# Forming the LayerNorm's channel sums from high and low parts in an encoder layer on one core

## The edit

The sum to be multiplied by ones is split: ScalarE copies it to `ln_high` in fp32r, VectorE subtracts that from the sum into `ln_low`, also fp32r, and TensorE multiplies both by an fp32r copy of the ones and accumulates them. The ones are copied by ScalarE at piece 13. The new tiles lie over tiles that are no longer in use. TensorE's sums move from pieces 16 and 26 to pieces 17 and 27, VectorE's centring from pieces 17-20 to 18-21, and ScalarE's logarithm from piece 28 to 29.

```diff
@@ -246,6 +246,10 @@
             ("ada", [P, 2, D], F32), ("acc", [P, D], F32), ("sg", [P, S], F32), ("u", [P, S + TAPS - 1], F32),
             ("masks_late", [P, len(HALVES), P // 2], F32), ("keys", [P, 2, HALF], F32), ("late_taps", [P, S], F32), ("late_next", [P, 2, S], F32)])
         ln_sum_, ln_sum_sq, ln_sq = sg, u[:, 0:S], ada
+        before = 2 * S + 3 * S + 5 * S + 4 * S + 4 * S + S + 2 * D + D + S + S + TAPS - 1 + 7 * 64 + 2 * HALF
+        _, ones_r, _, ln_high, ln_low = group([
+            ("before_ones_r", [P, before + HALF], F32), ("ones_r", [P, P], F32R), ("before_ln_high", [P, HALF - P], F32),
+            ("ln_high", [P, S], F32R), ("ln_low", [P, S], F32R)])
 
         wo_hi, wo_lo, x1, xs, tail_tmp = group([
             ("wo_hi", [P, N_OUT - WS, D], F32R), ("wo_lo", [P, N_OUT - WS, D], F32R), ("x1", [P, TT, D], F32),
@@ -327,6 +331,8 @@
         ln_pe = sem("ln_pe")
         ln_dve = sem("ln_dve")
         ln_act = sem("ln_act")
+        ln_high_ready = sem("ln_high_ready")
+        ln_low_ready = sem("ln_low_ready")
         ggb_pe = sem("ggb_pe")
         ggb_ready = sem("ggb_ready")
         tail_ss = sem("tail_ss")
@@ -1107,6 +1113,12 @@
 
             def ln_step(piece):
 
+                if piece == 13:
+                    act.activation(ones_r[:, :], ones[:, :], ACT.Copy).then_inc(ln_high_ready, 1)
+                if piece in (14, 25):
+                    act.wait_ge(ln_added, (CT - 1) * (1 if piece == 14 else 2))
+                    act.activation(ln_high[:, :], (ln_sum_ if piece == 14 else ln_sum_sq)[:, :], ACT.Copy
+                                   ).then_inc(ln_high_ready, 1)
                 if 20 <= piece < 24:
                     t = piece - 20
                     act.wait_ge(ln_dve, t + 1)
@@ -1115,7 +1127,7 @@
                     if t >= 2:
                         act.wait_ge(ln_added, CT - 1 + t - 1)
                     act.activation(ln_sq[:, t % 2, :], y4[:, t, :], ACT.Square).then_inc(ln_act, 1)
-                if piece == 28:
+                if piece == 29:
                     act.wait_ge(ln_pe, 2)
                     act.activation(pair[2][:, :], pair[2][:, :], ACT.Ln, scale=1.0 / (CT * P), bias=EPS).then_inc(ln_act, 1)
                     act.wait_ge(ln_act, CT + 1)
@@ -1623,10 +1635,14 @@
                     ln_sum(piece // 4)
                 if piece == 13:
                     ln_sum(3)
-                if 17 <= piece < 21:
-                    if piece == 17:
+                if piece in (15, 26):
+                    dve.wait_ge(ln_high_ready, 2 if piece == 15 else 3)
+                    dve.tensor_tensor(ln_low[:, :], (ln_sum_ if piece == 15 else ln_sum_sq)[:, :], ln_high[:, :],
+                                      ALU.subtract).then_inc(ln_low_ready, 1)
+                if 18 <= piece < 22:
+                    if piece == 18:
                         dve.wait_ge(ln_pe, 1)
-                    centre(piece - 17)
+                    centre(piece - 18)
                 if 22 <= piece < 25:
                     add_square(piece - 21)
             def split_head(n):
@@ -2069,20 +2085,23 @@
                         i_ = pe.transpose(dst[:, cols(i % 4)], on[:, i, :], ident[:, :])
                 i_.then_inc(pe_slots, 1)
 
-            def channel_sums(dst, src):
+            def channel_sums(dst):
                 for half in range(2):
                     cols = slice(half * HALF, (half + 1) * HALF)
-                    i_ = pe.matmul(dst[:, cols], ones[:, :], src[:, cols], start=True, stop=True)
+                    for part in (ln_high, ln_low):
+                        i_ = pe.matmul(dst[:, cols], ones_r[:, :], part[:, cols], start=part is ln_high,
+                                       stop=part is ln_low)
                 i_.then_inc(ln_pe, 1)
 
             def ln_step(piece):
-                if piece == 16:
-                    pe.wait_ge(ln_added, CT - 1)
-                    channel_sums(pair[2], ln_sum_[:, :])
-                if piece == 26:
-                    pe.wait_ge(ln_added, 2 * (CT - 1))
+                if piece == 17:
+                    pe.wait_ge(ln_high_ready, 2)
+                    pe.wait_ge(ln_low_ready, 1)
+                    channel_sums(pair[2])
+                if piece == 27:
+                    pe.wait_ge(ln_low_ready, 2)
                     pe.wait_ge(ln_dve, CT)
-                    channel_sums(pair[2], ln_sum_sq[:, :])
+                    channel_sums(pair[2])
             for period in range(5):
                 for piece in range(0 if period else 16, 40 if period < 4 else 32):
                     c, kt = divmod(piece, KT)
```

## The program it belongs to

```python
def layer_norm(x, g, b):
    xf = x.astype(jnp.float32)
    mu = jnp.mean(xf, axis=-1, keepdims=True)
    var = jnp.mean(jnp.square(xf - mu), axis=-1, keepdims=True)
    y = (xf - mu) * lax.rsqrt(var + EPS)
    return (y * g.astype(jnp.float32) + b.astype(jnp.float32)).astype(x.dtype)

def conformer_conv(val, gate, w, b, ln_g, ln_b):
    u = val * jax.nn.sigmoid(gate)
    y = lax.conv_general_dilated(u, w[:, None, :], ...) + b   # causal, depthwise, width 31
    return jax.nn.silu(layer_norm(y, ln_g, ln_b))
```

## Where the time went without the edit

| What | Value |
|---|---|
| median of 3 runs | 1134.15 us |
| the profiled execution's own time | 1134.64 us |
| its span, first to last instruction | 1132.8 us |
| TensorE (PE) busy | 1094.3 us, 97% |
| VectorE (DVE) busy | 819.0 us, 72% |
| GpSimd (POOL) busy | 742.9 us, 66% |
| ScalarE (ACT) busy | 486.8 us, 43% |
| mean granted clock of TensorE | 0.997 of full speed |
| chain that ended last | PE 93%, DVE 2%, ACT 1%, others 1% or less each |

### One profiled run, no edit

One profiled execution on the slowest core, in us unless ns is written; L12 is line 12 of the kernel. 1 busy time (PEld: TensorE's weight loads), 2 busy tenths in 40 slices (PEclk: granted clock), 3 DMA queues, 4 the chain that ended last, 5 costly groups with the idle time before them and its releaser, 6 DMA issues.

```text
span 1132.8 us, 14601 instructions
## 1 busy us (share of the span) xinstructions
PE 1094.3 (97%) x5172; PEld 910.0 (80%) x5172; DVE 819.0 (72%) x1177; ACT 486.8 (43%) x779; POOL 742.9 (66%) x648
## 2 busy tenths in 40 slices
PE   2899999999999999999999999999999999999996
PEld 1788888888887888878888888888888888888885
DVE  5976979978998655678776766666666666666658
ACT  5665565564642714344333333333333333332324
POOL 4179665683754640317978786868686869696976
PEclk9999999999999999999999999999999999999998
DMA  9644333332301161202322222212221222222225
GB/s 326 197 138 137 98 111 93 94 101 87 103 28 38 56 242 75 94 19 75 93 75 66 71 70 64 74 60 75 63 76 57 80 60 72 68 66 73 64 76 242
DMA packets 102376, 106.43 MB, mean 94 GB/s; under 512 B 4413, under 2 KB 82466, under 8 KB 102306
## 3 DMA queue, kind: packets, MB, share of 16 engines
q1 hardware_dynamic: 100848, 101.20, 28.5%
q10 hardware_dynamic: 1458, 4.31, 0.9%
HBM read 97.11 MB, written 8.39 MB: 93 GB/s over the span
## 4 chain that ended last, share of the span: by engine, by line
PE 93%; DVE 2%; ACT 1%; SPq 1%; issue 1%; DMA 1%; DVEq 0%; ACTq 0%
PE pair L2214 34%; PE pair L2012 23%; PE pair L2234 17%; PE pair L2120 7%; PE pair L2048 2%; PE pair L2257 2%; PE pair L2177 1%; PE pair L1975 1%; DMA x<-in_x 1%; SPq L536 1%; DVE acc L1368 1%; PE pair L2062 1%; PE pair L2043 1%; PE pair L1936 1%; PE pair L1924 1%
## 5 line engine op out<-in xcount | busy, mean ns | idle before, releaser
L1798 DVE TENSOR_TENSOR yt<-yt,pair 128x512 f32<-128x512 f32 x264 | 176.1, 683 | 34.7 <-PE pair L2234 34.7
L1489 DVE SCALAR_TENSOR_TENSOR pair<-u,conv_w_col,pair 128x512 f32<-128x512 f32 x208 | 140.6, 746 | 2.6 <-ACT pair L1093 1.4
L827 POOL TENSOR_TENSOR raw_r<-raw,w_hi 128x512 fp32r<-128x512 f32 x68 | 96.2, 1415 | 65.3 <-ACT w_hi L1224 65.3
L739 POOL TENSOR_TENSOR acc<-acc,ada 128x256 f32<-128x256 f32 x112 | 89.1, 827 | 58.8 <-ACT ada L1035 57.9
L2234 PE MATMUL pair<-w_hi,op_hi 128*128 128x512 f32 x280 | 109.2, 390 | 0.0
L2234 PE MATMUL pair<-w_hi,op_lo 128*128 128x512 f32 x280 | 109.1, 390 | 0.0
L2234 PE MATMUL pair<-w_lo,op_hi 128*128 128x512 f32 x280 | 109.0, 389 | 0.0
L836 POOL TENSOR_TENSOR w_lo<-w_lo_f,w_hi 128x512 fp32r<-128x512 f32 x70 | 95.1, 1359 | 0.0
L2214 PE MATMUL pair<-t_lo,w_hi 128*128 128x512 f32 x240 | 93.7, 391 | 0.0
L2214 PE MATMUL pair<-t_hi,w_hi 128*128 128x512 f32 x240 | 93.4, 389 | 0.0
L727 POOL TENSOR_TENSOR w_lo<-raw,w_hi 128x256 fp32r<-128x256 f32 x84 | 62.6, 777 | 25.8 <-ACT w_hi L991 25.7
(11 more groups left out here) (330 smaller groups left out, 2944.5 us busy)
## 6 DMA issues: line engine op xcount, KB each, us to landing
ada<-in_w_ada SPq DMA_DIRECT2D x48, 512.0 KB, 3.9
raw<-in_w_ffn_in SPq DMA_DIRECT2D x56, 256.0 KB, 2.9
raw<-in_w_in SPq DMA_DIRECT2D x24, 512.0 KB, 3.9
w_lo_f<-in_w_ffn_out SPq DMA_DIRECT2D x40, 256.0 KB, 3.0
w_hi_f<-in_w_ffn_out SPq DMA_DIRECT2D x30, 256.0 KB, 3.2
x<-in_x SPq DMA_DIRECT2D x8, 512.0 KB, 8.6
raw<-in_w_out SPq DMA_DIRECT2D x8, 512.0 KB, 3.4
x<-in_x SPq DMA_DIRECT2D x4, 1024.0 KB, 8.3
```

The lines of the kernel that those rows point to most:

```text
L739: i_ = pool.tensor_tensor(acc[:, cols], acc[:, cols], ada[:, n % 2, cols], ALU.add)
L827: pool.tensor_tensor(place_part(at), place_full(at), place_part(GU_HIGH[m % 3]), ALU.subtract).then_inc(gu_low, 1)
L1489: i_ = dve.scalar_tensor_tensor(out=dst, in0=tap_of(j + 1, h), scalar=tap_weight(j + 1, t), in1=dst, op0=ALU.mult, op1=ALU.add)
L1798: i_ = dve.tensor_tensor(dst, dst, bank(4 + t), ALU.add)
```

## Expected

TensorE was taken to bound the kernel around the LayerNorm. Products -1.6, first wait +0.8, second wait +3.3, less some 0.5 for a vanishing wait, gave about +2.0 us: 1136.1 us, range 1134.5 to 1137.8.

## Timing with the edit

The kernel needs nearly the same time, 0.42% more.

The changed kernel takes 1139.41 us (five runs, 1138.49 to 1139.79) against 1134.15 us before: a ratio of 1.0042, interval 1.003 to 1.0053, estimated over the single runs (the two medians alone give 1.0046). It is slower by 5.3 us. The profiled span went from 1132.8 to 1138.0 us, while TensorE's busy time hardly moved (1094.3 to 1094.8 us). VectorE is busy 4.3 us longer, ScalarE 2.2 us.

A forecast was written before the change was run, and what follows sets the result against it.

The forecast's parts named there:

- first sum: products, wait and a wait that vanishes: First channel sum: fp32r products 0.9 us instead of 1.7, a low-part wait of 0.4 to 1.2, some 0.5 possibly vanishing.
- second sum: products: Second channel sum on TensorE: four fp32r products taking 0.9 us in place of 1.7 us.
- wait ahead of the second sum: TensorE, done about 377.0, waits 2.8 to 4.0 us for a low part behind the head's normalisation; summed as +3.3.
- that TensorE bounds this stretch: Around the LayerNorm TensorE is busy without a gap; other engines matter only where it comes to wait for them.
- Both fp32r terms: At each channel sum, four fp32r products take 0.9 us instead of 1.7; the two calls save 1.6 us.
- later idle time would absorb nothing: After the sums, later work has slack and no later idle time of TensorE can absorb the added wait.
- both sides come earlier alike by what the first call saves: At the second sum, TensorE's arrival and the low part both move earlier equally, so 2.8 to 4.0 us of wait remains.
- the end of the low part: Second sum: VectorE's subtraction, free to start at 378.84, ends at 380.1, or near 381 if stretched.
- The wait of 0.4 to 1.2 us charged to the first sum: First sum: TensorE ready about 355.3, low part ending near 355.7 or up to 0.8 us later where GpSimd slows it.
- The strongest way to a slower kernel: GpSimd stretches both subtractions to two microseconds and the chain of squares moves later: over 0.2% slower, 1137.6 us.

## Review

### Why the prediction was wrong

The main cause of the 5.3 us: TensorE, busy without a gap here before, now stops for 5.0 us ahead of the second sum, because ScalarE's copy and VectorE's subtraction stand behind the normalisation of the recurrence's last head in those engines' order; and the granted clock falls to half in that wait and stays there for some 5 us of dense work, which costs another 2.0 to 2.2 us. With the copy and the subtraction moved ahead of the normalisation the wait was 0.73 us and the kernel took 1133.90 us, beside 1134.54 us before the change on that chip. With the wait filled by 4.7 us of products that are thrown away the clock stayed at full, and the kernel took 1137.97 us where the changed one took 1139.41 us in the same rounds.

The forecast was 1136.1 us, 2.0 us more than before, as the likeliest of a range of 1134.5 to 1137.8 us. Its terms against the traces:

| Term | Forecast, us | Shown, us |
|---|---|---|
| first sum: products, wait and a wait that vanishes | -0.8 + 0.8 - 0.5 | -1.1 |
| second sum: products | -0.8 | -0.7 |
| wait ahead of the second sum | +3.3 | +5.0 |
| half clock behind it | 0 | +2.2 |
| sum | +2.0 | +5.4 |

The shown values are differences of start times, first before, then after (a score block ahead of the first difference, the first pair of piece 26, the first output product):

```profile
347.08 1.13 PE L2048 MATMUL pair<-qk,keys 128*128 128x128 f32 x8
...
374.10 0.71 PE L2012 MATMUL pair<-hb_hi,w_hi 128*128 128x512 f32 x2
...
384.94 0.71 PE L2120 MATMUL pair<-w_hi,hb_hi 128*128 128x512 f32 x2
```

```profile
346.80 1.12 PE L2064 MATMUL pair<-qk,keys 128*128 128x128 f32 x8
...
372.75 0.71 PE L2028 MATMUL pair<-hb_hi,w_hi 128*128 128x512 f32 x2
...
390.11 0.71 PE L2139 MATMUL pair<-w_hi,hb_hi 128*128 128x512 f32 x2
```

The -1.1 is the difference from the score block to piece 26. The 5.0 runs from the end of piece 27 at 375.59 (last pair at 375.13 and its 0.46) to the sum at 380.57. The 2.2 is taken from the sum's start to the first output product, 9.54 us in the changed kernel and 7.34 with the wait filled (9.37 and 7.34, so 2.0, for the two kernels that ran in the same rounds). The 0.7 is that 7.34 against 8.00 before the change, piece 27 taken off. The span grew by 5.2 us; in the changed run the first 347 us, ahead of the changed code, were 0.3 us shorter.

- Right: that TensorE bounds this stretch and that the wait would be for the low part of the second sum. Both fp32r terms held: at full clock a sum costs 0.9 to 1.0 us instead of 1.7. With only the first sum split the kernel took 1133.06 us beside 1134.54 us before the change (ratio 0.9982 to 1.0), which agrees with the trace's 1.1 us and lies at the edge of what the runs resolve. Of that 1.1 us about 0.7 are products; the rest is a wait of 0.47 us for VectorE's `pmat` at 360.48 before, which vanished as forecast.
- Right: that later idle time would absorb nothing. From the first output product to the end it is 747.9 us in both traces.
- Wrong, the clock: the sum priced the wait ahead of the second sum, 2.8 to 4.0 us, at its own length and had no term for work at a lower clock behind it. The granted clock was 1.00 up to 378 us, 0.64 from 378 to 380 and 0.50 up to 385 us, that is the lower of the two levels, 1.2 instead of 2.4 GHz, and the products of the sum started 0.43 us apart instead of 0.23. The range ended at 1137.8 us, 1.6 us below the measured time; without the 2.2 us of this term the time would have lain inside it. The trace before could have warned of the price: from 30.3 to 34.1 us, behind the waits at the kernel's start, its 512-column products start 0.43 us apart, and 0.23 from 34.5 on.
- Wrong, the size of the wait: the forecast took it that "both sides come earlier alike by what the first call saves". They did not. TensorE came to the second sum at 375.59 instead of the forecast 377.0, 1.4 us earlier; the head's normalisation on VectorE started at 376.87 instead of 377.55, only 0.7 us earlier. ScalarE's squares and evacuations ahead of it follow VectorE's additions of squares, and the first of those moved from 367.92 to 367.25 only. VectorE's chain did not speed up with the engine that waits for it. The sum of the parts: by the forecast's own numbers the wait would be 3.1 us without a stretch (380.1 less 377.0; its lower bound of 2.8 us does not follow from them), 0.7 us come from this step and 1.2 us from the stretched subtraction, 5.0 us in all.
- Lucky, the end of the low part: it came at 380.51, inside the forecast 380.1 to 381, since two errors cancelled, a normalisation 0.7 us earlier and a subtraction 1.2 us longer. The subtraction took 2.44 us, twice the 1.22 us of the first one, while GpSimd subtracted from 377.09 to 379.44; the forecast's later end allowed about 2.2 us (381 less 378.84). The Trainium skill, page "SBUF — State Buffer", section "SBUF: two separate sides", says that a VectorE instruction with two inputs in SBUF and a GpSimd instruction that reads SBUF contend for a shared pair of ports, and that whichever starts first has it for the whole instruction while the other is blocked. The trace agrees nearly: the end of GpSimd's operation at 379.44 plus 1.22 us is 380.66, and the subtraction ended at 380.51. No kernel was run with GpSimd's subtraction moved away.
- The wait of 0.4 to 1.2 us charged to the first sum did not come: there the low part ended at 354.77 and TensorE's block ahead of the sum at about 355.0. VectorE was free earlier than forecast: a small product of 128x8 ahead of the low part took 0.16 us instead of 0.70, where GpSimd's products, beside which it ran before, now began at 353.81 instead of 352.15.
- The strongest way to a slower kernel, as forecast, was that GpSimd stretches both subtractions to two microseconds, at 1137.6 us. One of the two was stretched; the measured time lies 1.8 us above even this, and the 2.2 us of the clock had no term in it either.

What is left open: the timed gain of the filled wait, 1.4 us between medians, is less than the 2.0 us that its profiled stretch was shorter, 15.2 against 17.2 us. The two profiled runs themselves are 1.6 us apart (1140.05 and 1138.44 us): TensorE lost 0.4 us of the 2.0 again further on, where it waited 1.9 us instead of 1.5 for VectorE's `xs`. Runs of one kernel spread by 1 to 2 us, so the rest may be no difference at all.

### What to carry to other kernels

When a product is split so that other engines must prepare its operand, the product's own saving (here about 0.7 us a sum) is the small number; the large one is where the preparation stands in each engine's order, and how far ahead of the product its input is ready. The sum of squares was complete at 373.3 us, and its copy began at 376.8. A wait like this one, of 4.8 us on an otherwise full TensorE, is priced by more than its length: look at the granted clock behind it, and at the distance between the starts of like products. Both ways of closing the wait took the loss away, the preparation moved ahead and the sum moved behind other products of TensorE; the second put ScalarE's later steps back and opened a wait of 1.1 us further on. Neither is clearly faster than the kernel before: 1133.90 and 1134.31 us beside 1134.54, with intervals of the ratio that take in 1.

### What the runs showed of the hardware

One wait of 4.8 us in a stretch otherwise at full clock was enough: the granted clock fell to 0.50 before the wait was over and came back after about 5 us of dense matmuls (0.82 from 385 to 386 us, 1.00 from 386). Waits of 0.35, 0.4, 0.73 and 1.1 us there in the other kernels left it at 1.00. The Trainium skill, page "TensorE: Matmul & The Clock Gate", Part 1, says that the clock is gated by recent activity with the throttled level as the default. The fall in the idle time and the return behind it agree with that, as does the clock that stayed at 1.00 when the same 4.8 us were filled with products nobody uses.

Shorter waits can be followed by a fall too, and then while TensorE is at work again. In the two traces with the wait filled, TensorE had waited 1.97 and 1.85 us for VectorE's `acc` near the kernel's start, until 38.22 and 35.97 us. Behind that the granted clock was 0.50 from 40 to 42 us in the one and from 38 to 41 us in the other. In the six other traces the wait at that place was 0.57 to 1.27 us and the clock there stayed at 1.00.

The column of the granted clock cannot be trusted at the very start of these traces. In the kernel before it says 1.00 from 30 to 34 us, where the 512-column products start 0.43 us apart, as they do elsewhere at 0.50; in the changed kernel the same holds up to 33.4 us. There the distance between starts is the better sign.
